# Rounded and low parts in the down projection of keys, and three reordered stretches, in a hybrid encoder trunk

### What does this kernel compute?

```python
def mla_mixer(x, ...):
    cq = rms_norm(x @ w_dq, q_norm)
    q = (cq @ w_uq)
    ckv_full = x @ w_dkv
    ckv = rms_norm(ckv_full[..., :KV_LORA_RANK], kv_norm)
    k_rope = apply_rope(ckv_full[..., KV_LORA_RANK:], cos, sin)
    kv = (ckv @ w_ukv)
    ...

def conformer_conv_mixer(x, ...):
    h = x @ w_in + b_in
    h = h[..., :D] * jax.nn.sigmoid(h[..., D:])
    h = depthwise_conv(h, dw) + dw_b
    h = jax.nn.silu(layer_norm(h, ln_g, ln_b))
    return h @ w_out + b_out

def swiglu_ffn(x, w1, w3, w2):
    return (jax.nn.silu(x @ w1) * (x @ w3)) @ w2

for i in range(2):
    h = mla_mixer(x, ...) if i == 0 else conformer_conv_mixer(x, ...)
    x = layer_norm(ALPHA * x + h, ln_g[i, 0], ln_b[i, 0])
    x = layer_norm(ALPHA * x + swiglu_ffn(x, w1[i], w3[i], w2[i]), ln_g[i, 1], ln_b[i, 1])
```

### What was edited?

The down projection of token tiles 2 to 7 takes tokens and weights as rounded and low parts: ScalarE rounds (into `x_hi`, three buffers, and `wkv_hi`), GpSimd subtracts, in place over the `raw` slot for the tokens. In the convolution, block 2 of the input projection is cut in two parts, and the convolution of block 0 stands between them. In the second SwiGLU layer, ScalarE writes the rounded activation block by block straight from `z`, VectorE the low part, GpSimd the plain one; group 1 of the up projection runs block by block, first all products with the rounded activation, then those with the low one; and the order in which weight chunks are split ahead is another.

```diff
@@ -52,6 +52,7 @@
 REACH = OWN + SHIFTS * (STEPS - 1)
 STRIPS = [(r, c) for c in range(SHIFTS) for r in range(P // STRIP)]
 LAG = 3
+HIGH_TILES, PLAIN_TILES = 3, 2
 LAST_PARTS = [slice(0, 512), slice(512, 768), slice(768, 1024)]
 NT = SEQ // P
 ALPHA = float(4 ** 0.25)
@@ -182,6 +183,8 @@
         [raw] = region(0, ("raw", [P, RAW_SLOTS, D], F32))
 
         wkv_f, wq_f = region(74, ("wkv_f", [P, NK, KV_COLS], F32), ("wq_f", [P, NK, Q_RANK], F32))
+        [x_hi] = region(42, ("x_hi", [P, HIGH_TILES, D], F32R))
+        wkv_hi, wkv_lo = region(150, ("wkv_hi", [P, NK, KV_COLS], F32R), ("wkv_lo", [P, NK, KV_COLS], F32R))
         [uq_f] = region(94, ("uq_f", [P, PAIRS, NQ * 2 * P], F32))
 
         V_QUADS, V_STEPS = 3, 2 * QUADS
@@ -273,6 +276,8 @@
         masked, glu_done, taps_made, edge_done, shift_dve, shift_act, block_ps, block_out = (sem(n) for n in (
             "masked", "glu_done", "taps_made", "edge_done", "shift_dve", "shift_act", "block_ps", "block_out"))
         strips_ps, strips_done = sem("strips_ps"), sem("strips_done")
+        wkv_hi_done, wkv_lo_done, x_hi_done, x_lo_done = (sem(n) for n in (
+            "wkv_hi_done", "wkv_lo_done", "x_hi_done", "x_lo_done"))
         bias_laid, pre_dve, pre_pool, early_ps, early_scaled, early_gate = (sem(n) for n in (
             "bias_laid", "pre_dve", "pre_pool", "early_ps", "early_scaled", "early_gate"))
         gb_in, own_ps, ln_var, ln_rooted, ln_done = (sem(n) for n in (
@@ -382,6 +387,9 @@
         IN_WIDE = NF
         PRE_DVE = 4
         PRE_RANK = [0, 1, None, 2]
+
+        def lead(g):
+            return min(HIGHS, 7 + g)
 
         def pre_of(n):
             return pre_own if n == 3 else pre_wide
@@ -458,11 +466,19 @@
                 if t >= KV_BANKS:
                     pe.wait_ge(kv_scaled, t - KV_BANKS + 1)
                 for k in range(NK):
-                    if t == 0 and k % (NK // 2) == 0:
-                        pe.wait_ge(wkv_in[k // (NK // 2)], 16)
-                    if k == 0:
-                        wait_raw(pe, t)
-                    ins = mm(kv_bank(t)[:, 0:KV_COLS], x_tile(t, k), wkv_f[:, k, :], start=k == 0, stop=k == NK - 1)
+                    if t < PLAIN_TILES:
+                        if t == 0 and k % (NK // 2) == 0:
+                            pe.wait_ge(wkv_in[k // (NK // 2)], 16)
+                        if k == 0:
+                            wait_raw(pe, t)
+                        ins = mm(kv_bank(t)[:, 0:KV_COLS], x_tile(t, k), wkv_f[:, k, :], start=k == 0, stop=k == NK - 1)
+                    else:
+                        if k == 0:
+                            pe.wait_ge(wkv_lo_done, 2)
+                            pe.wait_ge(x_lo_done, t - PLAIN_TILES + 1)
+                        ins = product(kv_bank(t)[:, 0:KV_COLS],
+                                      (x_hi[:, t % HIGH_TILES, tok[k]], low_slots[raw_slot(t)][:, tok[k]]),
+                                      (wkv_hi[:, k, :], wkv_lo[:, k, :]), start=k == 0, stop=k == NK - 1)
                 ins.then_inc(ckv_ps, 1)
 
             def turn_tile(t):
@@ -861,14 +877,14 @@
                             ins.then_inc(y_ps, 1)
                     ins.then_inc(used, 1)
 
-            def wide_tiles(n, base, g, first):
+            def wide_tiles(n, base, g, first, parts=(0, 1)):
 
                 if g not in (0, 1, IN_WIDE, IN_WIDE + 1):
                     if g < IN_WIDE:
                         pe.wait_ge(wide_hid, g - 1)
                     else:
                         pe.wait_ge(glu_done, g - IN_WIDE - 1)
-                for part in range(2):
+                for part in parts:
                     weights = raw_chunk(base + part)
                     for k in range(NK):
                         if first and part == 0:
@@ -905,8 +921,14 @@
                 pe.wait_ge(block_out, b + 1)
                 return mm(MEAN[:, 0:OWN], ones[:], conv[:, b, :], start=b == 0, stop=b == NK - 1)
 
-            for b in range(1, NK):
-                wide_tiles(1, IN_CHUNK + 2 * b, IN_WIDE + b, b == 1)
+            wide_tiles(1, IN_CHUNK + 2, IN_WIDE + 1, True)
+            wide_tiles(1, IN_CHUNK + 4, IN_WIDE + 2, False, (0,))
+            convolve(0)
+            wide_tiles(1, IN_CHUNK + 4, IN_WIDE + 2, False, (1,))
+            convolve(1)
+            block_mean(0)
+            for b in range(3, NK):
+                wide_tiles(1, IN_CHUNK + 2 * b, IN_WIDE + b, False)
                 convolve(b - 1)
                 if b >= 2:
                     block_mean(b - 2)
@@ -921,6 +943,7 @@
             def turn_residual():
 
                 pe.wait_ge(hid_done, 1)
+                pe.wait_ge(act_f_done, NK)
                 for h in range(2):
                     for k in range(4):
                         ins = nc.tensor.transpose(bank[6 + h][:, tok[k]], act_f[:, 4 * h + k, :], ident[:])
@@ -928,8 +951,6 @@
 
             def up(g):
 
-                if g == 1:
-                    pe.wait_ge(act_lo_done, 1)
                 if g >= 3:
                     pe.wait_ge(hid_done, g - 1)
                 for kk in range(NK // 2):
@@ -939,6 +960,21 @@
                                        w_hi[:, halves[k % 2]], w_lo[:, halves[k % 2]], k == 0, k == NK - 1)
                     ins.then_inc(used, 1)
 
+            def up_first():
+
+                for k in range(NK):
+                    pe.wait_ge(act_hi_done, k + 1)
+                    w_hi, w_lo = chunk(FFN1_CHUNK + FIRST_RAW + k // 2)
+                    mm(bank[1][:], act_hi[:, k, :], w_hi[:, halves[k % 2]], start=k == 0, stop=False)
+                    mm(bank[1][:], act_hi[:, k, :], w_lo[:, halves[k % 2]], start=False, stop=False)
+                for k in range(NK):
+                    pe.wait_ge(act_lo_done, k + 1)
+                    c = FFN1_CHUNK + FIRST_RAW + k // 2
+                    ins = mm(bank[1][:], act_lo[:, k, :], high_ring[:, high_slot(c), halves[k % 2]],
+                             start=False, stop=k == NK - 1)
+                    if k % 2:
+                        ins.then_inc(used, 1)
+
             def turn_group(g):
 
                 pe.wait_ge(hid_done, g + 1)
@@ -948,10 +984,10 @@
                     ins = nc.tensor.transpose(bank[4 + g % 2][:, tok[b]], gate[:, g % 2, tok[b]], ident[:])
                 ins.then_inc(turn_ps, 1)
 
-            for g in range(1, GROUPS):
+            up_first()
+            for g in range(2, GROUPS):
                 up(g)
-                if g >= 2:
-                    turn_group(g - 1)
+                turn_group(g - 1)
                 if g == 2:
                     turn_residual()
 
@@ -1015,6 +1051,20 @@
                     ins = copy(k_f[QK:AUG, b, j, :], ident[0:2, j:j + 1].to_broadcast([2, SEQ]))
             ins.then_inc(aug_done, 1)
 
+            def weights_high(h):
+                act.wait_ge(wkv_in[h], 16)
+                s = slice(NK // 2 * h, NK // 2 * (h + 1))
+                copy(wkv_hi[:, s, :], wkv_f[:, s, :]).then_inc(wkv_hi_done, 1)
+
+            def tile_high(t):
+                wait_raw(act, t)
+                if t >= PLAIN_TILES + HIGH_TILES:
+                    act.wait_ge(ckv_ps, t - HIGH_TILES + 1)
+                copy(x_hi[:, t % HIGH_TILES, :], raw[:, t, :]).then_inc(x_hi_done, 1)
+
+            weights_high(0)
+            weights_high(1)
+            tile_high(2)
             act.wait_ge(ang_done, 1)
             act.wait_ge(cols_arrived, 16)
             activate(absr[:], ang[:], ACT.Abs).then_inc(act_steps, 1)
@@ -1055,7 +1105,9 @@
                 ins.then_inc(qn_f_done, 1)
 
             kv_squares(0)
+            tile_high(3)
             kv_squares(1)
+            tile_high(4)
             ckv_high(0)
             act.wait_ge(cq_ps, 1)
             activate(cq_square[:], bank[6][:, 0:NQ * WIN].rearrange("p (m n) -> p m n", m=NQ), ACT.Square
@@ -1063,6 +1115,8 @@
             ckv_high(1)
             kv_squares(2)
             for t in range(3, NT):
+                if t + 2 < NT:
+                    tile_high(t + 2)
                 kv_squares(t)
                 ckv_high(t - 1)
                 if t == 6:
@@ -1211,15 +1265,13 @@
             for m in range(NK):
                 act.wait_ge(gained, gained_before(2) + m + 1)
                 activate(act_3[:, m, :], conv[:, m, :], ACT.Silu, bias=cols[:, C_CB + m:C_CB + m + 1]).then_inc(act_done, 1)
-            high(chunk_item(FFN1_CHUNK + FIRST_RAW + 2))
+            high(chunk_item(FFN1_CHUNK + 2 * FIRST_RAW))
             squared(3, z)
             strip_rows(3)
             for k in range(NK):
                 act.wait_ge(gained, gained_before(3) + k // 4 + 1)
                 b = C_LB + 2 * NK + k
-                activate(act_f[:, k, :], z[:, k, 0:OWN], ACT.Identity, bias=cols[:, b:b + 1]).then_inc(act_f_done, 1)
-            act.wait_ge(act_f_done, NK)
-            copy(act_hi[:], act_f[:]).then_inc(act_hi_done, 1)
+                activate(act_hi[:, k, :], z[:, k, 0:OWN], ACT.Identity, bias=cols[:, b:b + 1]).then_inc(act_hi_done, 1)
 
```

(46 more changed lines are left out.)

### Where does the old version spend its time?

The page is one execution under the profiler, slowest core; times in us unless marked ns, Lnnn a source line. Parts: engine busy times, 40 slices in busy tenths (PEclk is TensorE's granted clock), DMA queues, the critical chain, the costliest instruction groups (busy, mean ns, idle before and its releaser), DMA issues.

```text
span 561.1 us, 9895 instructions; the slowest of 8 cores (558.4 to 561.1 us)
## 1 busy us (share of the span) xinstructions
PE 535.4 (95%) x4070; PEld 485.2 (86%) x4070; DVE 258.3 (46%) x554; ACT 196.6 (35%) x394; POOL 102.2 (18%) x133
## 2 busy tenths in 40 slices
PE   7899998999999999999999999998999989999995
PEld 6778886888888798999999999988997977888894
DVE  3324976766666423200000000046444249999774
ACT  3223574443433211200000100035435148987740
POOL 1122321709333422221220000031001020000000
PEclk8999999999999999999999999999999998999999
DMA  7894121103000089997877777744443867999601
GB/s 227 289 282 152 55 72 41 38 3 112 1 1 2 1 282 300 336 351 257 239 245 243 246 244 252 236 141 155 153 151 114 270 203 220 312 326 350 233 0 37
DMA packets 28267, 100.65 MB, mean 179 GB/s; under 512 B 3392, under 2 KB 3648, under 8 KB 28224
## 3 DMA queue, kind: packets, MB, share of 16 engines
q1 hardware_dynamic: 27360, 98.71, 54.2%
q0 software_dynamic: 288, 1.05, 0.5%
q10 hardware_dynamic: 576, 0.28, 0.2%
HBM read 99.50 MB, written 0.52 MB: 178 GB/s over the span
## 4 chain that ended last, share of the span: by engine, by line
PE 82%; DVE 9%; ACT 3%; DMA 3%; issue 2%; SPq 1%; DVEq 0%
PE bank L876 21%; PE st_ps L858 11%; PE st_ps L642 6%; PE bank L465 4%; PE bank L749 4%; PE bank L747 4%; PE bank L748 4%; PE bank L680 3%; DMA wq_f<-wq 3%; PE bank L451 3%; PE st_ps L900 2%; PE bank L616 2%; PE bank L453 2%; PE bank L452 2%; PE bank L659 2%; DVE low L1278 2%
## 5 line engine op out<-in xcount | busy, mean ns | idle before, releaser
L876 PE MATMUL bank<-act,raw 128*128 128x158 f32 x896 | 122.7, 298 | 0.2
L876 PEld LDWEIGHTS bank<-act,raw 128*128 128x128 f32 x896 | 121.2, 189 | 1.0 <-issue 0.8
L1278 DVE TENSOR_TENSOR low<-raw,high_ring 128x1024 fp32r<-128x1024 f32 x62 | 71.6, 1214 | 2.9 <-ACT high_ring L1008 2.9
L1008 ACT CAST high_ring<-raw 128x1024 fp32r<-128x1024 f32 x62 | 60.3, 1053 | 0.0
L1411 DVE TENSOR_REDUCE tile_max<-bank 128x1 f32<-128x512 f32 (+1 forms) x64 | 43.0, 683 | 20.1 <-PE bank L616 18.5
L858 PE MATMUL st_ps<-hid,raw 128*128 128x158 f32 x352 | 47.4, 297 | 0.0
L858 PEld LDWEIGHTS st_ps<-hid,raw 128*128 128x128 f32 x352 | 47.3, 190 | 0.0
L1524 DVE TENSOR_TENSOR hid<-bank,gate_s 128x158 f32<-128x158 f32 x21 | 6.8, 323 | 81.7 <-PE bank L876 81.7
L642 PE MATMUL st_ps<-qs_f,k_f 98*128 98x158 f32 x256 | 40.7, 300 | 1.4 <-ACT qs_f L1095 0.6
L642 PEld LDWEIGHTS st_ps<-qs_f,k_f 98*128 98x128 f32 x256 | 37.5, 190 | 4.8 <-ACT p_f L1106 2.6
L465 PE MATMUL bank<-wkv_f,raw 128*128 128x288 f32 x128 | 34.2, 424 | 2.5 <-DMA raw<-xt 2.5
(11 more groups left out here) (229 smaller groups left out, 903.7 us busy)
## 6 DMA issues: line engine op xcount, KB each, us to landing
raw<-chunks SPq DMA_DIRECT2D x164, 512.0 KB, 5.1
raw<-xt SPq DMA_DIRECT2D x8, 512.0 KB, 17.0
uq_f<-uq SPq DMA_DIRECT2D x8, 384.0 KB, 8.7
raw<-ukv SPq DMA_DIRECT2D x4, 512.0 KB, 11.4
wq_f<-wq SPq DMA_DIRECT2D x2, 768.0 KB, 14.6
wkv_f<-wkv SPq DMA_DIRECT2D x2, 576.0 KB, 8.4
gb<-rows_in POOLq DMA_DIRECT2D x2, 512.0 KB, 4.8
out_rows<-res SPq DMA_DIRECT2D x2, 256.0 KB, 2.1
```

The lines of the kernel that those rows point to most:

```text
L876: ins = mm(wide_bank(g, part)[:, wide], weights[:, tok[k]], (act_1, act_2)[n][:, k, :], start=k == 0, stop=k == NK - 1)
L1008: ins = copy(h, r)
L1278: ins = tt(l, r, h, sub)
```

### What were the times without the change?

| | before |
|---|---|
| time, median of 3 runs | 565.45 us (562.52 to 647.67) |
| the profiled execution's own time | 562.95 us |
| its span on the slowest core | 561.1 us |
| TensorE busy | 535.4 us (95%) |
| VectorE / ScalarE / GpSimd busy | 258.3 / 196.6 / 102.2 us |
| share of the last chain on TensorE | 82% |
| read from HBM | 99.50 MB |
| median span of die 0 / die 1 | 559.8 / 560.0 us |

### Faster or slower?

Faster: a run takes 1.4% less time than it did.

| | before | after |
|---|---|---|
| time, median of 6 runs | 564.86 us (562.47 to 647.67) | 556.39 us (555.68 to 571.48) |
| the profiled execution's own time | 562.95 us | 555.8 us |
| its span on the slowest core | 561.1 us | 553.8 us |
| TensorE busy | 535.4 us | 531.3 us |
| VectorE / ScalarE / GpSimd busy | 258.3 / 196.6 / 102.2 us | 270.8 / 203.4 / 127.7 us |

The ratio is 0.9857, 95% interval 0.9823 to 0.9891: the kernel became 1.4% faster. In some executions of every kernel some cores ran at a lower granted clock (571.48 and 647.67 us above); ratios and comparisons leave those out, so the difference of the two medians above (8.5 us) is a little larger than that of the undisturbed executions (564.27 and 556.32 us, 8.0 us).

What follows compares the result with a forecast made beforehand. The prediction took the kernel as bound by TensorE for nearly all its span; 3.8 us (first stage), 1.5 us (convolution) and 3.3 us (second up projection) sum to 8.6 us off about 564 us, giving 556 us, range 551 to 563.

Steps and rivals of the forecast that it cites:

- The convolution: Before the convolution's first block: TensorE's idle 1.55 us is filled by half a block of projection, saving 1.5 us.
- The second up projection: Second SwiGLU layer: the 2.35 us stall and most of the 3 us half-clock stretch go; 3.5 to 4 us, counted 3.3.
- two more chunks split ahead: Second up projection: with parts released block by block, this removes the stall and most of the slow stretch, 3.5 to 4 us.
- may keep some: Second up projection: VectorE, busy right behind, may keep some of the 3.5 to 4 us, so 3.3 us was counted.
- The first stage: Down projection, six key tiles: rounded matmuls cut 4.05 us to some 3.35 us per tile, saving about 4.2 us, counted 3.8.
- a GpSimd that just keeps up: First stage: low tile about 2.5 us, with its root 3.3 us per tile, barely fitting TensorE's pace of about 4 us.
- The strongest way to a slower kernel: First stage: GpSimd slows beside VectorE to 4.5 us and more per low tile; 12 us lost, 571 us; slower's chance 0.03.

### Why was the prediction right in its time, and wrong in two of its terms?

Forecast were 556 us and a gain of 8.6 us in three terms; measured were 556.39 us and 8.5 us by the medians, 7.3 us by the spans of the profiled executions. Two terms were off by about 3.5 and 2 us in opposite directions, and the sum hid it: that the total came out is luck in that part. The main cause of the faster kernel is the second up projection, 5.4 us, by the new order of splitting weight chunks together with the earlier start.

**The convolution: right.** Forecast was 1.5 us, from an idle time of 1.55 us before its first block, filled by half a block of projection. The idle time is gone, and the stretch that holds it went from 83.37 to 81.75 us on every core. No run undid this part alone.

**The second up projection: right in that it gained, too small, and for a wrong reason in part.** Forecast were 3.3 us, from a stall of 2.35 us and some 1.5 us of matmuls at half the granted clock behind it. Measured were 5.4 us from the sums of the norm before this layer to the end. The stall did go. But the half clock had cost nothing in the kernel before: cores whose clock fell and cores whose clock did not both took 14.23 us from the first up matmul to the transposes of the residual. In 464 to 466 us, the kernel before, core 3 and then core 0, by windows (busy us and count of TensorE, its weight loads, VectorE, ScalarE, GpSimd; then the granted clock, the DMA share, GB/s):

```profile
464.00:466.00 2.00, 2.00 (x6) 1.62 (x5) 1.81 (x9) 0.64 (x3) 0.00 (x0) 0.50 0.00 0
```

```profile
464.00:466.00 2.00, 2.00 (x10) 1.50 (x8) 0.86 (x1) 2.00 (x4) 0.00 (x0) 1.00 0.75 270
```

What ended that stretch was VectorE's product of group 1 (`gate`). The kernel before, core 3: TensorE's wait for it (us in total, times, longest), and VectorE's timeline:

```profile
PE st_ps L948 <- DVE gate L1604: 1.1, 1, 1.1
```

```profile
471.40 4.62 DVE L1278 TENSOR_TENSOR low<-raw,high_ring 128x1024 fp32r<-128x1024 f32 x4
475.94 0.41 DVE L1604 TENSOR_TENSOR gate<-bank,gate 128x256 f32<-128x256 f32 x1
```

Five cores, at a fallen clock, waited 1.1 to 1.3 us for the product, and three at full clock 2.1 us: VectorE reached it at the same distance on all, behind four subtractions for chunks that were needed only later. The kernel after has no such wait. There the product comes before those subtractions:

```profile
465.79 0.41 DVE L1660 TENSOR_TENSOR gate<-bank,gate 128x256 f32<-128x256 f32 x1
466.12 5.75 DVE L1331 TENSOR_TENSOR low<-raw,high_ring 128x1024 fp32r<-128x1024 f32 x5
```

The forecast names "two more chunks split ahead", but gives them no term of their own and books them to the stall and the slow stretch. Most of the gain hung on the new order: with the old order put back and the early start kept, the stretch from the sums of the norm to the residual took 27.58 us; with the old start put back and the new order kept, 25.85 us on cores at full clock and 27.5 us on cores whose clock fell; with both changed 23.23 us, with neither 28.85 us. So with VectorE out of the way the lower clock does cost its 1.6 us, and only the earlier start takes that away. That VectorE "may keep some" saw the limit, and did not follow what the change did to it.

**The first stage: wrong.** Forecast were 3.8 us, from a matmul of 288 rounded columns every 134 ns (it is 133) and a GpSimd that just keeps up, 3.3 us per tile. The stretch gave 0.3 us. TensorE's own saving was right: with the six subtractions moved to VectorE it was 4.14 us on each core. The step that failed is the price of the work on GpSimd. As time in GpSimd's queue it was about right (2.38 us for a subtraction, forecast 2.5); but it was reckoned as that only, and in truth it held VectorE too. A sum of 0.18 us lasted 2.64 us beside a subtraction of 2.34 us, TensorE stood still for 1.6 us on every core, and on four of the eight (2, 3, 5 and 6, the slower ones, 553.2 to 553.8 us) the granted clock then fell, so that tile 5 with its sums took 5.76 us (core 3) and not 4.25 us (core 1, full clock). Up to 1.1 us more went by before the first rounded products, which waited for the low part of tile 2. With two waits added, so that GpSimd began that one subtraction only after VectorE's rotary sum and two diagonals, the stretch fell from 26.8 to 24.4 us and no core's clock fell there. The strongest way to a slower kernel had GpSimd slowing beside VectorE; it was the other way round. GpSimd's subtractions took 2.34 to 2.42 us, with VectorE held beside them or not, and VectorE was held.

The kernel before shows the hold in one place on every core, which could have been read: seven of its eight rotary sums take 0.18 us, and the eighth, which starts beside a subtraction of GpSimd for other weights, ends with it (core 3):

```profile
55.20 2.35 POOL L1648 TENSOR_TENSOR ukv_lo<-raw,ukv_hi 128x1024 fp32r<-128x1024 f32 x1
...
55.98 1.61 DVE L1331 TENSOR_TENSOR rot<-rope_a,rope_b 128x32 f32<-128x32 f32 x1
```

The Trainium skill bears on this in SBUF — State Buffer, section Who interferes with whom: an instruction of VectorE with two inputs in SBUF contends with one of GpSimd that reads SBUF, and so does one of VectorE in a mode that uses both pairs of its ports, and the loser is blocked for the whole of the other's instruction; one with at most one input in SBUF, outside those modes, does not contend. By that rule the trace agrees in the sum (two inputs in SBUF, 0.18 to 2.64 us) and in the scaling `kv_s` from PSUM, which stayed at 0.47 us throughout. For the diagonals (one tensor in SBUF, 0.42 to 2.53 us) it would take a mode with both port pairs, and which mode they ran in no trace here shows.

### What carries over to other kernels?

Work moved to GpSimd is not free for VectorE: look for short VectorE instructions on the critical path that read only SBUF, and let them go first, by a wait on GpSimd if need be, or keep the work on VectorE where it has room. Cover all of them: with one wait the hold moved to the next instruction and still cost 1.57 us. A stretch at the lower clock level costs only what the engine that ends the stretch lets through (nothing here while VectorE came last, 1.6 us once it did not), so ask first who arrives last. Where a stall is filled, check the next engine's queue as well; here start and order gave 1.3 and 1.4 to 3.0 us alone and 5.6 us together, and a total that comes out right is no proof of its terms.

### What did the runs show of the hardware?

- A VectorE instruction can be held across the change from one GpSimd instruction to the next. In the kernel after, the sum started at 37.95 us, when GpSimd was at its roots; those ended at 38.21 us and the subtraction started at 38.19 us, and the sum ended only behind the subtraction, at 40.59 us. That the roots held it until then is inferred from the order. Where the cosines' arguments are made, two VectorE instructions of 0.23 us lasted 2.53 and 2.55 us, each until one of the two GpSimd subtractions for the weights (2.6 us each) had ended.
- The same stall brings the lower clock level on some cores and not on others: after 1.6 us of idle in the kernel after on four of eight cores (down to 0.50 in windows of 2 us), after 2.35 us before the second up projection, in the kernel before, on five of eight. The first made those cores 1.5 us slower over tiles 5 to 7 (11.5 us against 9.98 us for 72 matmuls), the second cost nothing.
- With the subtractions on VectorE, the first stage took the same time on each core to 0.02 us (22.98 to 23.00); with them on GpSimd, it spread over 2 us.
